# Joining gate and up of a feed-forward tile in one operation, and gating two tiles at a time

## The chip, the cores and the metric

The kernel runs on the 8 cores of one Trainium2 chip. It is one program, each core with its own share of the tokens and with no exchange between cores. The metric is the device time of the slowest core, in microseconds (us). Each core has five engines that run their own instruction streams and meet only at semaphores: TensorE (PE in the profile; PEld is its weight load) multiplies matrices out of SBUF into PSUM, VectorE (DVE), ScalarE (ACT) and GpSimd (POOL) do the elementwise work, and SyncE (SP) issues the transfers.

## The reference

One layer of a streaming encoder over 1024 prompt tokens and 64 sample tokens of width 1024: `h = x + W_out [attention]`, `y = h + SwiGLU(RMSNorm(h))`, then a last RMSNorm. The change lies in the feed-forward part alone:

```python
def _swiglu(h, g, w_gate, w_up, w_down):
    n = _rms_norm(h, g)
    dt = n.dtype
    return (jax.nn.silu(n @ w_gate.astype(dt)) * (n @ w_up.astype(dt))) @ w_down.astype(dt)
```

The hidden width is `D_FF = 2816`, which is 22 tiles of 128. All is in float32.

## The kernel before, in words

Each core owns 128 prompt tokens and 8 sample tokens (`TOK = 136`). Before the feed-forward stage it computes keys and values, the attention of its own tokens and the output projection; the feed-forward stage takes the last 110 us or so.

**Matrix products in three terms.** Every float32 weight is split into a high part (`ff_hi`, made by ScalarE, `high_part`, L1217) and the low part that is left (`ff_lo`, in bfloat16, made by VectorE as weight minus high part, `low_part`, L1373). The input is split in the same way. TensorE multiplies the high weight with both parts of the input side by side (272 columns, L1606) and the low weight with the input (136 columns, L1612). A bank of PSUM thus holds two halves of 136 columns, and VectorE adds them with a reduction that reads PSUM (`join`, L1383).

**Units.** The weights come in units of 128 x 1024: two for each tile f of the hidden width (unit 2f is gate, unit 2f+1 is up), 44 in all, and then 24 units of `w_down` (three for each of 8 output tiles, with 8, 8 and 6 blocks; the order of the first six is `DOWN_UNITS`). `ff_hi` and `ff_lo` have 6 places, so the split of a unit is made 6 units ahead of its use; ScalarE waits for TensorE to have used a place (`unit_used`). TensorE's results go around 6 banks.

**The order on each engine is written out by hand.** For tile f VectorE runs: `gate_join(f)`, the low part of the unit six further on, `up_join(f)`, another low part, `multiply(f-1)` (product of up and gated, L1401), `hidden_low(f-2)` (the low part of that product, L1406). GpSimd multiplies the joined gate by the tokens' 1/rms (`gate_in`, L1107), and then copies the product of the tile before to bfloat16 (`hidden_bf`, L1110). ScalarE runs the two high parts, `gate(f-1)` (Silu, L1223) and `hidden_high(f-2)` (L1227). TensorE's products with `w_down` read `hidden` tile by tile, its first units beginning before the last tiles are made.

All of VectorE's low parts, products and `hidden_low` read two tensors in SBUF; its joins read PSUM alone.

Of the kernel before, what the change touches and what calls it, by code (L numbers as in the profile page):

```python
# [26 lines left out]
P = 128  # L27
# [807 lines left out]
def attend_and_feed(nc, t, s):  # L835
# [53 lines left out]
    with ExitStack() as ctx:  # L889
# [3 lines left out]
        def sem(name):  # L893
            return ctx.enter_context(nc.semaphore(name))
# [10 lines left out]
        with ExitStack() as early:  # L905
# [14 lines left out]
        gate_in, up_in = sbuf("gate_in", [P, FF_SLOTS, TOK]), sbuf("up_in", [P, FF_SLOTS, TOK])  # L920
# [21 lines left out]
        row_done, gate_summed, gate_scaled, up_summed = (  # L942
            sem(n) for n in ("rstd_row_done", "gate_summed", "gate_scaled", "up_summed"))
# [60 lines left out]
        def ff_bank(n):  # L1004

            return 1 + n % FF_BANKS

        def wait_split(eng, i):

# [80 lines left out]
        @block.gpsimd  # L1090
        def _(pool):
            def to_rstd(x, ms_done, rstd_done, count=1):
                pool.wait_ge(ms_done, count)
                nc.gpsimd.tensor_tensor(x, x, t["neg_half"][0:x.shape[0], 0:x.shape[1]], ALU.pow).then_inc(rstd_done, 1)


            to_rstd(o_stats[:, 0, 1], head_ms, head_rstd)
            to_rstd(o_stats[0:OWN_S, 1, 1], head_ms, head_rstd, 2)

            to_rstd(ms[:], h_ms, h_rstd, 2)  # L1100
            for f in range(NF + 1):
                if f < NF:
                    if f == 0:
                        pool.wait_ge(row_done, 1)
                    pool.wait_ge(gate_summed, f + 1)
                    x = gate_in[:, f % FF_SLOTS]
                    nc.gpsimd.tensor_tensor(x, x, rstd_row[:], ALU.mult).then_inc(gate_scaled, 1)  # L1107
                if f >= 1:
                    pool.wait_ge(product_done, f)
                    nc.gpsimd.tensor_copy(hidden_bf[:, f - 1], product[:, (f - 1) % FF_SLOTS]).then_inc(hidden_bf_done, 1)  # L1110
            to_rstd(ms[:], y_ms, y_rstd, 2)
            pool.wait_ge(t["kv_stored"], 64)

        @block.scalar
        def _(act):
# [103 lines left out]
            def gate(f):  # L1219
                act.wait_ge(gate_scaled, f + 1)  # L1220
                if f >= FF_SLOTS:
                    act.wait_ge(product_done, f - FF_SLOTS + 1)
                nc.scalar.activation(gated[:, f % FF_SLOTS], gate_in[:, f % FF_SLOTS], ACT.Silu).then_inc(gate_done, 1)  # L1223

            def hidden_high(f):
                act.wait_ge(product_done, f + 1)
                nc.scalar.copy(hidden[:, f, 0:TOK], product[:, f % FF_SLOTS]).then_inc(hidden_hi_done, 1)  # L1227

            def y_square(j):

# [19 lines left out]

            for f in range(NF):
                next_high(U_FF + 2 * f)
                if f >= 1:
                    gate(f - 1)
                if f < NF - 1:
                    next_high(U_FF + 2 * f + 1)
                if f >= 2:
                    hidden_high(f - 2)
            gate(NF - 1)
            hidden_high(NF - 2)  # L1260
            hidden_high(NF - 1)
            next_high(U_DOWN - 1)
            for n, (j, part) in enumerate(DOWN_UNITS):
# [7 lines left out]
        def _(dve):  # L1271
# [111 lines left out]
                nc.vector.tensor_reduce(dst, ps[:, bank, 0:2 * TOK].rearrange("p (c n) -> p n c", n=TOK), AX.X,  # L1383
                                        ALU.add).then_inc(joined, 1)

            def gate_join(f):
                dve.wait_ge(unit_used, U_FF + 2 * f + 1)
                if f >= FF_SLOTS:
                    dve.wait_ge(gate_done, f - FF_SLOTS + 1)
                join(gate_in[:, f % FF_SLOTS], ff_bank(2 * f), gate_summed)  # L1390

            def up_join(f):
                dve.wait_ge(unit_used, U_FF + 2 * f + 2)
                join(up_in[:, f % FF_SLOTS], ff_bank(2 * f + 1), up_summed)

            def multiply(f):
                dve.wait_ge(gate_done, f + 1)
                dve.wait_ge(up_summed, f + 1)
                if f >= FF_SLOTS:
                    dve.wait_ge(hidden_bf_done, f - FF_SLOTS + 1)  # L1400
                nc.vector.tensor_tensor(product[:, f % FF_SLOTS], up_in[:, f % FF_SLOTS], gated[:, f % FF_SLOTS],  # L1401
                                        ALU.mult).then_inc(product_done, 1)

            def hidden_low(f):
                dve.wait_ge(hidden_hi_done, f + 1)
                nc.vector.tensor_tensor(hidden[:, f, TOK:], product[:, f % FF_SLOTS], hidden[:, f, 0:TOK].bitcast(F32),  # L1406
                                        ALU.subtract).then_inc(hidden_lo_done, 1)

            for j in range(KD):
                dve.wait_ge(unit_used, U_OUT + j + 1)  # L1410
# [11 lines left out]
                    low_part(split_no[i] + SPLIT)  # L1422

            for f in range(NF):
                gate_join(f)
                if f == 0:
                    tokens_ms(h_summed, h_ms)
                next_low(U_FF + 2 * f)
                if f == 0:
                    rstd_diagonals(h_rstd, h_diagonals)  # L1430
                if f == 1:
                    dve.wait_ge(h_spread, 1)
                    nc.vector.tensor_copy(rstd_row[:], ps[:, 0, 8:8 + TOK]).then_inc(row_done, 1)  # L1433
                up_join(f)
                if f < NF - 1:
                    next_low(U_FF + 2 * f + 1)
                if f >= 1:
                    multiply(f - 1)
                if f >= 2:
# [28 lines left out]
        def _(pe):  # L1468
# [164 lines left out]
            for f in range(NF):  # L1633
                for e in range(2):
                    i, bank = U_FF + 2 * f + e, ff_bank(2 * f + e)
                    if f >= 3:
                        pe.wait_ge(up_summed if e else gate_summed, f - 2)
                    unit_high(i, bank, hg, True, gained if f == e == 0 else nothing)
                    if f == e == 0:
                        pe.wait_ge(hg_bf_done, KD)  # L1640
                    unit_low(i, bank, hg_bf, True)
                    if f == e == 0:
                        token_sums(h_squared, h_added, h_summed)
                    if f == 1 and e == 0:
                        spread_rstd(h_diagonals, h_spread)
            for number, (j, part) in enumerate(DOWN_UNITS):
                i, bank, (a, n) = U_DOWN + number, ff_bank(2 * NF + j), DOWN_AT[part]
                if part == 0:
                    if j >= FF_BANKS:
                        pe.wait_ge(y_joined, j - FF_BANKS + 1)  # L1650
                    else:
                        f, e = divmod(2 * NF + j - FF_BANKS, 2)
                        pe.wait_ge(up_summed if e else gate_summed, f + 1)

                def hidden_made(e):
                    pe.wait_ge(hidden_lo_done, a + e + 1)

                unit_high(i, bank, hidden[:, a:a + n], part == 0, hidden_made if j == 0 else nothing)
                if j == 0:
                    pe.wait_ge(hidden_bf_done, a + n)  # L1660
# [128 lines left out]
```

## Time and profile before

| | |
|---|---|
| runs | 459.41, 461.88, 462.34 us; median 461.88 us |
| the profiled execution | 462.19 us, of which the slowest core's span (core 5) is 460.4 us |
| spans of the 8 cores | 452.7 to 460.4 us |
| TensorE busy over the span | 424.3 us (92%) |
| VectorE busy over the span | 247.5 us (54%) |
| feed-forward stage on core 5 | gate and up from 339.9 us, `w_down` from 414.3 us, last product before 451.1 us |

All stretches are on core 5, in us from the start of its span. Busy time of TensorE counts instructions that are in flight, so a busy TensorE is not one at its peak. On VectorE the record of an instruction overlaps the start of the next by some 0.09 us, so the pace is read from start to start.

### The profile page before, as it was taken

The page shows a single profiled execution, that of the slowest core. Times are in us where ns is not written, and L with a number is a line of the kernel's source. Part 1 is how long each engine was busy: PE and PEld are TensorE (multiplying, and loading weights), DVE is VectorE, ACT ScalarE, POOL GpSimd, SP SyncE. Part 2 cuts the span into 40 slices and gives each one's busy share as a digit, 9 for nine tenths or more (in the row PEclk, how much of TensorE's full clock was granted, in tenths as well). Part 3 has the DMA queues.
Part 4 walks back from the last instruction along what each step waited for, and adds up shares of the span by engine and source line. Part 5 has one row for each costly group of instructions (what it writes and reads, how often), then busy time and mean ns, then how long its engine had stood idle before and what let it go on. Part 6 is the DMA issues. An engine that isn't in the chain of part 4 may idle for free. (4 is left out here: it accounts for less than half of the span.)

```text
span 460.4 us, 7484 instructions; the slowest of 8 cores (452.7 to 460.4 us)
## 1 busy us (share of the span) xinstructions
PE 424.3 (92%) x3071; PEld 366.4 (80%) x3071; DVE 247.5 (54%) x421; ACT 189.5 (41%) x305; POOL 68.8 (15%) x74
## 2 busy tenths in 40 slices
PE   5896999999999999989999978857989999999993
PEld 5796999998887777657888546646989999997992
DVE  2599133450331800004000389867476999999994
ACT  3891002020110400035111377633666777776761
POOL 0368030000000100000000000000003455453000
PEclk9988999998999999999999999997978899999996
DMA  7961743456768806542000099951529999995001
GB/s 159 321 233 54 266 140 93 138 172 194 227 192 286 172 0 217 197 136 91 1 0 0 1 269 322 326 203 46 183 67 310 354 331 306 280 283 178 1 1 48
DMA packets 26657, 78.26 MB, mean 170 GB/s; under 512 B 2816, under 2 KB 5632, under 8 KB 26496
## 3 DMA queue, kind: packets, MB, share of 16 engines
q1 hardware_dynamic: 26176, 76.22, 53.5%
q0 software_dynamic: 448, 1.57, 0.9%
q8 instruction: 24, 0.39, 0.3%
q14 instruction: 9, 0.07, 0.1%
HBM read 75.66 MB, written 2.13 MB: 169 GB/s over the span
## 5 line engine op out<-in xcount | busy, mean ns | idle before, releaser
L643 PE MATMUL ps<-xg_hi,w_hi 128*128 128x364 f32 (+1 forms) x192 | 68.6, 357 | 9.3 <-DVE kT L472 4.1
L644 PE MATMUL ps<-xg_lo,w_hi 128*128 128x364 f32 (+1 forms) x192 | 65.5, 341 | 0.0
L1606 PE MATMUL ps<-hg,ff_hi 128*128 128x272 f32 x352 | 57.6, 308 | 1.2 <-DVE hg L1378 1.2
L814 PE MATMUL ps<-w_hi,xg_hi 128*128 128x512 f32 (+1 forms) x144 | 57.6, 400 | 0.0
L816 PE MATMUL ps<-w_hi,xg_lo 128*128 128x512 f32 (+1 forms) x144 | 56.3, 391 | 0.0
L815 PE MATMUL ps<-w_lo,xg_hi 128*128 128x512 f32 (+1 forms) x144 | 56.2, 390 | 0.0
L643 PEld LDWEIGHTS ps<-xg_hi,w_hi 128*128 128x128 f32 x192 | 38.4, 200 | 15.3 <-issue 5.1
L1606 PEld LDWEIGHTS ps<-hg,ff_hi 128*128 128x128 f32 x352 | 48.9, 199 | 1.5 <-DVE hg L1378 1.4
L438 DVE TENSOR_TENSOR w_lo<-ring_a,w_hi 128x1024 fp32r<-128x1024 f32 (+1 forms) x16 | 21.3, 1339 | 51.8 <-ACT w_hi L306 51.8
L646 PE MATMUL ps<-xg_hi,w_lo 128*128 128x364 f32 (+1 forms) x192 | 43.9, 339 | 0.0
L644 PEld LDWEIGHTS ps<-xg_lo,w_hi 128*128 128x128 f32 x192 | 38.7, 202 | 0.0
L646 PEld LDWEIGHTS ps<-xg_hi,w_lo 128*128 128x128 f32 x192 | 34.9, 199 | 0.0
L306 ACT CAST w_hi<-ring_a 128x1024 fp32r<-128x1024 f32 (+1 forms) x16 | 15.9, 1006 | 43.8 <-PE ps L646 43.2
L814 PEld LDWEIGHTS ps<-w_hi,xg_hi 128*128 128x128 f32 (+1 forms) x144 | 26.2, 182 | 9.4 <-issue 3.2
L1373 DVE TENSOR_TENSOR ff_lo<-kT,ff_hi 128x1024 bf16<-128x1024 f32 (+1 forms) x27 | 31.9, 1189 | 1.1 <-ACT ff_hi L1217 1.1
L1373 DVE TENSOR_TENSOR ff_lo<-v,ff_hi 128x1024 bf16<-128x1024 f32 (+1 forms) x27 | 31.7, 1189 | 1.6 <-ACT ff_hi L1217 1.5
L816 PEld LDWEIGHTS ps<-w_hi,xg_lo 128*128 128x128 f32 (+1 forms) x144 | 26.2, 182 | 6.8
L815 PEld LDWEIGHTS ps<-w_lo,xg_hi 128*128 128x128 f32 (+1 forms) x144 | 26.2, 182 | 6.1
L1107 POOL TENSOR_TENSOR gate_in<-gate_in,rstd_row 128x136 f32<-128x136 f32 x22 | 28.4, 1293 | 10.7 <-DVE rstd_row L1433 5.4
L1606 PE MATMUL ps<-hidden,ff_hi 128*128 128x272 f32 x176 | 28.9, 302 | 1.1 <-DVE ff_lo L1373 0.8
L1612 PE MATMUL ps<-hg_bf,ff_lo 128*128 128x136 bf16 x352 | 29.9, 231 | 0.0
L335 ACT ACTIVATE v<-ps,rstd_col 128x512 f32<-128x512 f32 (+1 forms) x18 | 11.9, 688 | 43.3 <-PE ps L816 41.5
(177 smaller groups left out, 672.6 us busy)
## 6 DMA issues: line engine op xcount, KB each, us to landing
v<-in_w_gu SPq DMA_DIRECT2D x18, 512.0 KB, 7.4
v<-in_k_cache SPq DMA_DIRECT2D x16, 512.0 KB, 5.7
v<-in_v_cache SPq DMA_DIRECT2D x16, 512.0 KB, 6.2
kT<-in_w_gu SPq DMA_DIRECT2D x16, 512.0 KB, 11.3
ring_a<-in_w_kv SPq DMA_DIRECT2D x14, 512.0 KB, 6.1
ring_a<-in_w_gu SPq DMA_DIRECT2D x10, 512.0 KB, 7.5
v<-in_w_q SPq DMA_DIRECT2D x8, 512.0 KB, 5.7
kT<-in_w_down SPq DMA_DIRECT2D x8, 512.0 KB, 5.7
```

The lines of the kernel that those rows point to most:

```text
L306: nc.scalar.copy(w_hi[:, i % WSLOTS, rest(i)], ring_a[:, i % RAW, rest(i)]).then_inc(w_hi_done, 1)
L438: nc.vector.tensor_tensor(w_lo[:, i % WSLOTS, rest(i)], ring_a[:, i % RAW, rest(i)], w_hi[:, i % WSLOTS, rest(i)].bitcast(F32), ALU.subtra ...
L643: nc.tensor.matmul(out, w[0], xg_hi[:, k, a:a + n], start=(k == 0), stop=False)
L644: nc.tensor.matmul(out, w[0], xg_lo[:, k, a:a + n], start=False, stop=False)
L646: last = nc.tensor.matmul(ps[:, 3 * (u % 2) + c, 0:n], w[1], xg_hi[:, k, a:a + n], start=False, stop=(k == KD - 1))
L814: nc.tensor.matmul(out, x[0], w[0], start=(k == 0), stop=False)
L815: nc.tensor.matmul(out, x[0], w[1], start=False, stop=False)
L816: last = nc.tensor.matmul(out, x[1], w[0], start=False, stop=(k == KD - 1))
L1107: nc.gpsimd.tensor_tensor(x, x, rstd_row[:], ALU.mult).then_inc(gate_scaled, 1)
L1373: nc.vector.tensor_tensor(halves(split(ff_lo, i)), stored(i), halves(split(ff_hi, i).bitcast(F32)), ALU.subtract).then_inc(ff_lo_done, 1)
L1606: nc.tensor.matmul(ps[:, bank, 0:2 * TOK], w[:, e], x[:, e], start=(begins and e == 0), stop=False)
L1612: last = nc.tensor.matmul(ps[:, bank, 0:TOK], w[:, e], x[:, e], start=False, stop=(ends and e == w.shape[1] - 1))
```

## The change

Gate and up of tile f lie in neighbouring banks, and one reduction over both (`join_pair`) now takes the place of `gate_join` and `up_join`; it stands where `up_join` stood. `multiply`, `gate`, `hidden_high`, `hidden_low` and GpSimd's copy take a pair of tiles (g = tiles 2g and 2g+1) in one instruction of 272 columns: `gate(g)` and `multiply(g)` run in the tile 2g+2, `hidden_high(g)` and `hidden_low(g)` in the tile 2g+3. GpSimd still scales each tile's gate by itself and copies after every second tile. One semaphore, `summed`, stands for both joins, and TensorE waits for it before it reuses a bank. After the last tile the one remaining low part (and high part) comes before the last pair instead of after it.

```diff
-            for f in range(NF + 1):
-                if f < NF:
...
-                if f >= 1:
-                    pool.wait_ge(product_done, f)
-                    nc.gpsimd.tensor_copy(hidden_bf[:, f - 1], product[:, (f - 1) % FF_SLOTS]).then_inc(hidden_bf_done, 1)
+            for g in range(NF // 2 + 1):
+                if g < NF // 2:
+                    for f in (2 * g, 2 * g + 1):
...
+                        pool.wait_ge(summed, f + 1)
+                        x = gate_up[:, f % FF_SLOTS, 0]
+                        nc.gpsimd.tensor_tensor(x, x, rstd_row[:], ALU.mult).then_inc(gate_scaled, 1)
+                if g >= 1:
+                    pool.wait_ge(product_done, g)
+                    nc.gpsimd.tensor_copy(hidden_bf[:, 2 * g - 2:2 * g], product[:, pair_slots(g - 1)]).then_inc(hidden_bf_done, 1)
...
+            def gate(g):
+                act.wait_ge(gate_scaled, 2 * g + 2)
...
+                nc.scalar.activation(gated[:, pair_slots(g)], gate_up[:, pair_slots(g), 0], ACT.Silu).then_inc(gate_done, 1)
...
-            def gate_join(f):
-                dve.wait_ge(unit_used, U_FF + 2 * f + 1)
...
-            def up_join(f):
...
+            def join_pair(f):
+
+                b = ff_bank(2 * f)
+                dve.wait_ge(unit_used, U_FF + 2 * f + 2)
                 if f >= FF_SLOTS:
...
+                nc.vector.tensor_reduce(gate_up[:, f % FF_SLOTS], ps[:, b:b + 2, 0:2 * TOK].rearrange("p b (c n) -> p b n c", n=TOK),
+                                        AX.X, ALU.add).then_inc(summed, 1)
...
             for f in range(NF):
-                gate_join(f)
...
                 next_low(U_FF + 2 * f)
...
-                up_join(f)
+                join_pair(f)
                 if f < NF - 1:
                     next_low(U_FF + 2 * f + 1)
-                if f >= 1:
-                    multiply(f - 1)
-                if f >= 2:
-                    hidden_low(f - 2)
-            multiply(NF - 1)
-            hidden_low(NF - 2)
-            hidden_low(NF - 1)
+                if f >= 2 and f % 2 == 0:
+                    multiply(f // 2 - 1)
+                if f >= 3 and f % 2:
+                    hidden_low(f // 2 - 1)
             next_low(U_DOWN - 1)
+            multiply(NF // 2 - 1)
+            hidden_low(NF // 2 - 1)
...
                     if f >= 3:
-                        pe.wait_ge(up_summed if e else gate_summed, f - 2)
+                        pe.wait_ge(summed, f - 2)
```

**VectorE in the middle of the stage.** One tile before (`gate_in` and `up_in` are the joins, `ff_lo` the low parts of the weights, `hidden` the low part of a product):

```order
L1383 TENSOR_REDUCE gate_in<-ps 128x136 [waits gate_done,unit_used]
L1373 TENSOR_TENSOR ff_lo<-kT,ff_hi 128x1024 [waits ff_hi_done]
L1383 TENSOR_REDUCE up_in<-ps 128x136 [waits unit_used]
L1373 TENSOR_TENSOR ff_lo<-ring_a,ff_hi 128x1024 [waits ff_hi_done]
L1401 TENSOR_TENSOR product<-up_in,gated 128x136 [waits up_summed,gate_done]
L1406 TENSOR_TENSOR hidden<-product,hidden 128x136 [waits hidden_hi_done]
```

and two tiles now, from an odd tile's join on:

```order
L1397 TENSOR_REDUCE gate_up<-ps 128x272 [waits gate_done,unit_used]
L1378 TENSOR_TENSOR ff_lo<-kT,ff_hi 128x1024 [waits ff_hi_done]
L1410 TENSOR_TENSOR hidden<-product,hidden 128x2x136 [waits hidden_hi_done]
L1378 TENSOR_TENSOR ff_lo<-kT,ff_hi 128x1024 [waits ff_hi_done]
L1397 TENSOR_REDUCE gate_up<-ps 128x272 [waits gate_done,unit_used]
L1378 TENSOR_TENSOR ff_lo<-ring_a,ff_hi 128x1024 [waits ff_hi_done]
L1405 TENSOR_TENSOR product<-gate_up,gated 128x272 [waits gate_up_summed,gate_done]
L1378 TENSOR_TENSOR ff_lo<-v,ff_hi 128x1024 [waits ff_hi_done]
```

Before, the low part behind `gate_in` was followed by the join `up_in`, which reads PSUM; now the low part behind a join is followed by `hidden` or `product`, and that by another low part, so that two or three operations with two inputs in SBUF stand in a row.

**VectorE at the end of the gate and up tiles.** Before, from the last tile's `gate_join` on:

```order
L1383 TENSOR_REDUCE gate_in<-ps 128x136 [waits gate_done,unit_used]
L1373 TENSOR_TENSOR ff_lo<-ring_a,ff_hi 128x768 [waits ff_hi_done]
L1383 TENSOR_REDUCE up_in<-ps 128x136 [waits unit_used]
L1401 TENSOR_TENSOR product<-up_in,gated 128x136 [waits hidden_bf_done,up_summed,gate_done]
L1406 TENSOR_TENSOR hidden<-product,hidden 128x136 [waits hidden_hi_done]
L1401 TENSOR_TENSOR product<-up_in,gated 128x136 [waits hidden_bf_done,up_summed,gate_done]
L1406 TENSOR_TENSOR hidden<-product,hidden 128x136 [waits hidden_hi_done] x2
L1373 TENSOR_TENSOR ff_lo<-kT,ff_hi 128x768 [waits ff_hi_done]
```

and now:

```order
L1378 TENSOR_TENSOR ff_lo<-ring_a,ff_hi 128x768 [waits ff_hi_done]
L1397 TENSOR_REDUCE gate_up<-ps 128x272 [waits gate_done,unit_used]
L1410 TENSOR_TENSOR hidden<-product,hidden 128x2x136 [waits hidden_hi_done]
L1378 TENSOR_TENSOR ff_lo<-kT,ff_hi 128x768 [waits ff_hi_done]
L1405 TENSOR_TENSOR product<-gate_up,gated 128x272 [waits hidden_bf_done,gate_up_summed,gate_done]
L1410 TENSOR_TENSOR hidden<-product,hidden 128x2x136 [waits hidden_hi_done]
```

The last low part of the stage moved ahead of the last product, and both tiles of the last pair wait for the second one's join.

## Rows read from the trace of the kernel before

**Rows 1.** The head of the page.

```profile
span 460.4 us, 7484 instructions; the slowest of 8 cores (452.7 to 460.4 us)
```

**Rows 2.** Windows: us; busy of PE, PEld, DVE, ACT, POOL; granted clock; DMA; GB/s.

```profile
354.00:421.40 67.40, 67.23 (x676) 64.44 (x674) 67.40 (x122) 49.86 (x81) 33.63 (x41) 0.96 0.97 308
344.40:346.30 1.90, 1.90 (x9) 1.84 (x9) 1.36 (x3) 0.19 (x1) 1.42 (x1) 0.50 1.05 319
```

**Rows 3.** Timeline of VectorE, one tile: start, us, engine, line, operation, out<-in, shapes.

```profile
388.87 0.44 DVE L1383 TENSOR_REDUCE gate_in<-ps 128x136 f32<-128x272 f32 x1
389.22 1.22 DVE L1373 TENSOR_TENSOR ff_lo<-v,ff_hi 128x1024 bf16<-128x1024 f32 x1
390.35 0.44 DVE L1383 TENSOR_REDUCE up_in<-ps 128x136 f32<-128x272 f32 x1
390.70 1.22 DVE L1373 TENSOR_TENSOR ff_lo<-v,ff_hi 128x1024 bf16<-128x1024 f32 x1
391.83 0.30 DVE L1401 TENSOR_TENSOR product<-up_in,gated 128x136 f32<-128x136 f32 x1
392.04 0.30 DVE L1406 TENSOR_TENSOR hidden<-product,hidden 128x136 fp32r<-128x136 f32 x1
```

**Rows 4.** Timeline of VectorE where the gate and up tiles begin.

```profile
351.68 0.43 DVE L1383 TENSOR_REDUCE up_in<-ps 128x136 f32<-128x272 f32 x1
353.64 1.23 DVE L1373 TENSOR_TENSOR ff_lo<-v,ff_hi 128x1024 bf16<-128x1024 f32 x1 [1.53 <-ACT ff_hi L1217]
...
358.38 0.43 DVE L1383 TENSOR_REDUCE gate_in<-ps 128x136 f32<-128x272 f32 x1
```

**Rows 5.** Timeline of VectorE from the last tile's gate join on.

```profile
419.36 0.44 DVE L1383 TENSOR_REDUCE gate_in<-ps 128x136 f32<-128x272 f32 x1
419.71 0.95 DVE L1373 TENSOR_TENSOR ff_lo<-ring_a,ff_hi 128x768 bf16<-128x768 f32 x1
420.57 0.44 DVE L1383 TENSOR_REDUCE up_in<-ps 128x136 f32<-128x272 f32 x1
...
421.38 0.36 DVE L1401 TENSOR_TENSOR product<-up_in,gated 128x136 f32<-128x136 f32 x1
```

**Rows 6.** Timeline of TensorE, the first units of w_down and the seventh.

```profile
414.25 1.23 PE L1606 MATMUL ps<-hidden,ff_hi 128*128 128x272 f32 x8
415.78 1.26 PE L1606 MATMUL ps<-hidden,ff_hi 128*128 128x272 f32 x8
...
425.16 1.11 PE L1606 MATMUL ps<-hidden,ff_hi 128*128 128x272 f32 x7
```

**Rows 7.** Timeline of GpSimd in the gate and up tiles.

```profile
352.28 0.47 POOL L1107 TENSOR_TENSOR gate_in<-gate_in,rstd_row 128x136 f32<-128x136 f32 x1
...
388.81 0.30 POOL L1110 CAST hidden_bf<-product 128x136 bf16<-128x136 f32 x1 [1.42 <-DVE product L1401]
389.39 1.39 POOL L1107 TENSOR_TENSOR gate_in<-gate_in,rstd_row 128x136 f32<-128x136 f32 x1 [0.28 <-DVE gate_in L1383]
...
421.28 0.30 POOL L1110 CAST hidden_bf<-product 128x136 bf16<-128x136 f32 x1 [0.29 <-DVE product L1401]
```

**Rows 8.** Timeline of VectorE near the kernel's start, operations with two SBUF inputs.

```profile
30.48 1.28 DVE L458 TENSOR_TENSOR kT<-kT 128x1088 f32<-128x1088 f32 x1
31.68 1.34 DVE L451 SCALAR_TENSOR_TENSOR xg_lo<-v,gain,xg_hi 128x1088 fp32r<-128x1088 f32 x1
32.95 3.61 DVE L458 TENSOR_TENSOR kT<-kT 128x1088 f32<-128x1088 f32 x1
```

**Rows 9.** Timeline of GpSimd in the same stretch.

```profile
31.84 3.57 POOL L270 TENSOR_TENSOR kT<-kT 128x1088 f32<-128x1088 f32 x1 [3.70 <-DVE kT L458]
```

**Rows 10.** Timeline of ScalarE: the table load before the first Silu, and one Silu.

```profile
350.32 1.28 ACT L1223 ACT_TABLE_LOAD   x1
...
390.81 0.32 ACT L1223 ACTIVATE gated<-gate_in 128x136 f32<-128x136 f32 x1 [0.77 <-POOL gate_in L1107]
```

**Rows 11.** Timeline of TensorE in the window of clock 0.50.

```profile
344.40 2.16 PE L1606 MATMUL ps<-hg,ff_hi 128*128 128x272 f32 x8
```

More of the change, by code:

```diff
@@ L941, in attend_and_feed @@
         ff_hi_done, ff_lo_done = sem("ff_hi_done"), sem("ff_lo_done")
-        row_done, gate_summed, gate_scaled, up_summed = (
-            sem(n) for n in ("rstd_row_done", "gate_summed", "gate_scaled", "up_summed"))
+        row_done, summed, gate_scaled = sem("rstd_row_done"), sem("gate_up_summed"), sem("gate_scaled")
         h_added, h_diagonals, h_spread = sem("h_added"), sem("h_diagonals"), sem("h_spread")
@@ L1006, in ff_bank, with pair_slots @@
             return 1 + n % FF_BANKS
+        assert NF % 2 == 0 and FF_SLOTS == 4
+        def pair_slots(g):
+            return slice(2 * g % FF_SLOTS, 2 * g % FF_SLOTS + 2)
         def wait_split(eng, i):
@@ L1217, in high_part, with hidden_high @@
                     nc.scalar.copy(halves(split(ff_hi, i)), stored(i)).then_inc(ff_hi_done, 1)
[L1219 to L1227, printed above, removed]
+            def gate(g):
+                act.wait_ge(gate_scaled, 2 * g + 2)
+                if g >= 2:
+                    act.wait_ge(product_done, g - 1)
+                nc.scalar.activation(gated[:, pair_slots(g)], gate_up[:, pair_slots(g), 0], ACT.Silu).then_inc(gate_done, 1)
+            def hidden_high(g):
+                act.wait_ge(product_done, g + 1)
+                nc.scalar.copy(hidden[:, 2 * g:2 * g + 2, 0:TOK], product[:, pair_slots(g)]).then_inc(hidden_hi_done, 1)
             def y_square(j):
@@ L1252, in _ @@
                 next_high(U_FF + 2 * f)
-                if f >= 1:
-                    gate(f - 1)
+                if f >= 2 and f % 2 == 0:
+                    gate(f // 2 - 1)
                 if f < NF - 1:
                     next_high(U_FF + 2 * f + 1)
-                if f >= 2:
[L1258 to L1261, printed above, removed]
+                if f >= 3 and f % 2:
+                    hidden_high(f // 2 - 1)
             next_high(U_DOWN - 1)
+            gate(NF // 2 - 1)
+            hidden_high(NF // 2 - 1)
             for n, (j, part) in enumerate(DOWN_UNITS):
@@ L1384, in join, with multiply, hidden_low @@
                                         ALU.add).then_inc(joined, 1)
-            def gate_join(f):
-                dve.wait_ge(unit_used, U_FF + 2 * f + 1)
+            def join_pair(f):
+                b = ff_bank(2 * f)
+                dve.wait_ge(unit_used, U_FF + 2 * f + 2)
                 if f >= FF_SLOTS:
-                    dve.wait_ge(gate_done, f - FF_SLOTS + 1)
-                join(gate_in[:, f % FF_SLOTS], ff_bank(2 * f), gate_summed)
-            def up_join(f):
[L1393 to L1401, printed above, removed]
+                    dve.wait_ge(gate_done, f // 2 - 1)
+                nc.vector.tensor_reduce(gate_up[:, f % FF_SLOTS], ps[:, b:b + 2, 0:2 * TOK].rearrange("p b (c n) -> p b n c", n=TOK),
+                                        AX.X, ALU.add).then_inc(summed, 1)
+            def multiply(g):
+                dve.wait_ge(gate_done, g + 1)
+                dve.wait_ge(summed, 2 * g + 2)
+                if g >= 2:
+                    dve.wait_ge(hidden_bf_done, g - 1)
+                nc.vector.tensor_tensor(product[:, pair_slots(g)], gate_up[:, pair_slots(g), 1], gated[:, pair_slots(g)],
                                         ALU.mult).then_inc(product_done, 1)
[L1404 to L1407, printed above, removed]
+            def hidden_low(g):
+                dve.wait_ge(hidden_hi_done, g + 1)
+                nc.vector.tensor_tensor(hidden[:, 2 * g:2 * g + 2, TOK:], product[:, pair_slots(g)],
+                                        hidden[:, 2 * g:2 * g + 2, 0:TOK].bitcast(F32), ALU.subtract).then_inc(hidden_lo_done, 1)
             for j in range(KD):
@@ L1433, in _ @@
                     nc.vector.tensor_copy(rstd_row[:], ps[:, 0, 8:8 + TOK]).then_inc(row_done, 1)
-                up_join(f)
+                join_pair(f)
                 if f < NF - 1:
                     next_low(U_FF + 2 * f + 1)
-                if f >= 1:
-                    multiply(f - 1)
-                if f >= 2:
-                    hidden_low(f - 2)
-            multiply(NF - 1)
-            hidden_low(NF - 2)
-            hidden_low(NF - 1)
+                if f >= 2 and f % 2 == 0:
+                    multiply(f // 2 - 1)
+                if f >= 3 and f % 2:
+                    hidden_low(f // 2 - 1)
             next_low(U_DOWN - 1)
+            multiply(NF // 2 - 1)
+            hidden_low(NF // 2 - 1)
             for n, (j, part) in enumerate(DOWN_UNITS):
@@ L1652, in _ @@
                         f, e = divmod(2 * NF + j - FF_BANKS, 2)
-                        pe.wait_ge(up_summed if e else gate_summed, f + 1)
+                        pe.wait_ge(summed, f + 1)
                 def hidden_made(e):
-                    pe.wait_ge(hidden_lo_done, a + e + 1)
+                    pe.wait_ge(hidden_lo_done, (a + e) // 2 + 1)
                 unit_high(i, bank, hidden[:, a:a + n], part == 0, hidden_made if j == 0 else nothing)
                 if j == 0:
-                    pe.wait_ge(hidden_bf_done, a + n)
+                    pe.wait_ge(hidden_bf_done, (a + n) // 2)
                 unit_low(i, bank, hidden_bf[:, a:a + n], part == len(DOWN_AT) - 1)
```

9 lines of the change are left out of this document (3 added, 6 removed).

## The prediction

> **What bounds the kernel now.** I read the windows first: in the gate and up tiles VectorE is busy for 67.4 us of 67.4, while TensorE has the clock at 0.96 [rows 2]. Both look full, so the timelines have to say which one ends last. On VectorE one tile is six operations back to back, with spacings of 0.35, 1.13, 0.35, 1.13, 0.21 and, for the last, 0.21 as well: 3.38 us [rows 3]. From the gate join of tile 3 at 358.38 to that of tile 21 at 419.36 there are 18 tiles in 60.98 us [rows 4, 5], so 3.39 each: VectorE never stops. TensorE takes 1.53 us for a unit at full clock [rows 6], 3.06 for a tile, and is the faster one. It stays busy only because it began behind; its debt comes due at the end. Six units from 414.25 should take 4 x 1.53 + 2 x 1.15 (two have six blocks instead of eight) = 8.4 us; the seventh unit began at 425.16, after 10.9 [rows 6]. So TensorE lost 2.5 us waiting for VectorE's low parts and for `hidden`. **VectorE's pace in the gate and up tiles sets when `w_down` can go on**, and a tenth of a us per tile counts 18 times and more. After that point TensorE has the path to the end.
>
> **What the change takes from VectorE.** The spacings lie on one line: 0.21 us for 136 elements and 1.13 for 1024 give 1.04 ns per element and 0.07 us per instruction; a join that reads 272 then comes to 0.35, as in the row [rows 3]. So a double join is 544 x 1.04 ns + 0.07 = 0.635 us and a product or `hidden_low` of two tiles 0.35. Two tiles now need 4 x 1.13 + 2 x 0.635 + 2 x 0.35 = 6.49 us instead of 6.78: 0.29 less. Bounds: the double join saves nothing (0.70), or all of its 0.07.
>
> The Trainium skill (VectorE: DVE Perf Modes, The TRN2 errata) gives a fixed cost of 120 cycles at 0.96 GHz for an operation that reads PSUM and 58 for one that reads SBUF; by that, an estimate, two tiles would save 2 x 0.125 + 2 x 0.06 = 0.37 us, and the sum below would be 0.9 us lower. The join's spacing of 0.35 us, of which 0.28 is its elements, does not show such a cost.
>
> **What the change adds: GpSimd now stands in VectorE's way.** GpSimd's product of 136 columns took 0.47 us while VectorE was idle, and 1.39 us in the middle of the tiles [rows 7]. It began at 389.39, after VectorE's low part had begun (389.22), and ended at 390.78, 0.43 us after the join that follows had begun (390.35) [rows 3, 7]: it stood still for the low part and ran under the join, which reads PSUM only. That cost VectorE nothing. What it costs when the next operation also reads two tensors in SBUF, the start of the kernel shows. GpSimd's sum begins at 31.84 under a VectorE operation that ends its turn at 32.95, and ends at 35.41; the VectorE operation that begins at 32.95 takes 3.61 us where the same one takes 1.28 alone [rows 8, 9]. So GpSimd, which waited, had the next turn, and VectorE lost 2.33 of the 2.46 us that GpSimd ran: all but 0.13.
>
> The Trainium skill (SBUF — State Buffer, Who interferes with whom) says the same as a rule: an operation of VectorE with two inputs in SBUF and one of GpSimd that reads SBUF exclude each other for a whole instruction, and a reduction of PSUM does not take part. The trace agrees, with 1.39 against 0.47 us and 3.61 against 1.28. The rule speaks against this change, since it moves the join away from behind the low part.
>
> In the new order the low part after a join is followed by `hidden_low` (odd tiles) or `multiply` (even tiles), and after an odd tile by one more low part. Per two tiles, then:
> - GpSimd's two products, each 0.43 us in turn: VectorE loses 0.43 - 0.13 = 0.30 twice, 0.60. Bounds: 0 (the first rival) and 0.43 each; I take 0.30, the kinds being those of [rows 8, 9].
> - GpSimd's copy of two tiles comes right behind the odd tile's product, and VectorE has given `hidden_low` its turn in between; so the copy delays the low part after it. A copy of one tile ended at 389.11 (388.81 + 0.30), 0.24 us after VectorE had gone from a `hidden_low` to the join of 388.87 [rows 3, 7]; two tiles take between 0.24 and 0.48, I take 0.35, so 0.22 is lost. That copies count too shows at 421.38: the product there took 0.36 instead of 0.30 us while the copy of 421.28 ran to 421.58 [rows 3, 5, 7].
>
> Two tiles: 6.49 + 0.60 + 0.22 = **7.31 us against 6.78**. Nine pairs, tiles 3 to 20: 65.8 against 61.0, **+4.8 us**.
>
> **Ahead of it.** VectorE waits 1.53 us at 353.64 for a high part [rows 4], because ScalarE stands at the first Silu with its table load of 1.28 us [rows 10]. Now the first Silu comes a tile later: the low part follows the join of 351.68 at 352.3, the next is held by GpSimd to some 354.9, the join of tile 2 ends at 355.5, and there VectorE waits for table, Silu and high part until about 356.25; low part and first product end at 357.8. Tile 3 begins 0.6 us earlier than the 358.38 of before: **-0.6** (0 to -1).
>
> **Behind it.** Before, 5.8 us pass from the last gate join (419.36) to the seventh unit (425.16) [rows 5, 6]. Now, from the same place: low part 0.86 and join 0.635 (1.50); `hidden_low` 0.35 (1.85); GpSimd's product 0.43, under which the last low part waits: 0.86 + 0.30 (3.0); Silu of two tiles, 0.32 and somewhat more, lies beside it [rows 10]; the product, with the copy before it, 0.22 + 0.35 + 0.09 to its end (3.7); ScalarE's high part of two tiles about 0.43 (4.1); `hidden_low` 0.44 (4.6); TensorE's last two tiles, the low blocks and one more unit 0.28 + 0.32 + 1.15 (6.35). So **+0.6**. Moving the last low part forward costs nothing of its own: before, it held up the sixth unit; now it lies in the wait for GpSimd.
>
> **What costs nothing.** ScalarE has 49.9 busy us of 67.4 [rows 2] and per pair two Silus and two high parts of products become one of each; its next high part is due at VectorE about 0.8 us after the new Silu allows it. TensorE's wait for both joins of a tile before it reuses the gate bank comes one low part later than before; while VectorE sets the pace this only decides where TensorE waits. No transfer, weight load or matmul is added.
>
> **Sum.** -0.6 + 4.8 + 0.6 = +4.8 us. Against the profiled execution's own 462.19 us (1.8 us outside its span of 460.4 [rows 1]) that is 467.0; the median of the runs, 461.88, lies 0.3 below it. Forecast: **467.0 us**. Within the forecast the copy's bounds (0.11 to 0.35 lost) move it by -1.0 to +1.2, the join's by +1.3, the start's by -0.4 to +0.6, GpSimd's turn at its upper bound by +2.3: 464.5 to 469.5 with some of it at once. The chance of this case is 0.64. A measurement of this kernel tells about 1% (4.6 us) from no change, so the forecast lies just beyond that edge.
>
> **Rivals.**
> 1. *GpSimd's turn costs VectorE nothing*, for instance since short operations slip past it. VectorE then runs at 6.49 per pair: 9 pairs 58.4, -2.6, and -0.6 at the start; TensorE can give back no more than its 2.5 us of waiting: **459.7 us**. For it: the few hundredths at 421.38 are all that a short operation shows. Against: [rows 8, 9]. It decides at 2d + c = 0.29 us per pair (d the loss per product, c per copy): below that the change is not slower. Chance 0.14.
> 2. *GpSimd loses every turn* until the next join. Then the odd tile's product ends 3.67 us after the start of its join instead of 2.2, Silu and high part follow to 5.1, and the low part that VectorE would reach at 3.9 waits 1.2: 7.7 per pair, **470.5 us**. Against it: in [rows 8, 9] GpSimd had its turn at once. Chance 0.07.
> 3. *The clock falls* while TensorE waits some 2 us for the last `hidden`. In the window after its wait for hg the granted clock was 0.50, that is 1.2 GHz, and eight matmuls took 2.16 us instead of 1.23 [rows 2, 6, 11]; with the rest of that stretch about 1.5 us more: **468.5 us**. Against it: the wait at the same place before left the matmuls at 1.11 for seven [rows 6]. Chance 0.10.
> 4. *The double join is no cheaper*, or dearer, across two banks: 0.14 per pair, **468.6 us**. Chance 0.05.
>
> **Range and chances.** 463.8 to 470.2 us leaves out the first rival, a part of the second, and the outer ends. Faster by over 1% (below 457.3) would take more than the first rival has: 0.03. Within 1%: the first rival and the lower two fifths of the forecast, 0.37. Slower by over 1% (above 466.5): 0.60.
>
> **What would show it.** After the change VectorE's spacing from join to join should be about 3.65 us; `hidden_low` and `multiply` of two tiles should take some 0.74 us, not 0.44; GpSimd's product should stay at 1.39; the low part behind `hidden_low` should be longer than the others by 0.2; TensorE should wait for low parts or joins from about 390 us on. If `multiply` and `hidden_low` take 0.44, the first rival holds; if GpSimd's product in odd tiles takes over 2 us and ScalarE holds up VectorE, the second. The prediction is wrong above all if GpSimd's turn is shorter in this place than the 0.43 us that it takes under a join.

## The result and the profile after

The median after the change is 466.95 us, against 460.64 us for the kernel before in the same comparison; the ratio is 1.0129, with a 95% interval of 1.0078 to 1.0181. The forecast was 467.0 us. The change makes the kernel slower by 1.3%. One run after the change, of 481.55 us, was in a slower state, in which one half of the cores has a mean clock of 0.91; such runs are left out of the ratio (a median of 466.59 against 460.64 us without this one) and of every time below. The profiled execution took 466.59 us.

```profile
span 464.8 us, 7387 instructions; the slowest of 8 cores (456.9 to 464.8 us)
```

This head of the page answers [rows 1]: 97 instructions fewer, and 4.4 us more on the slowest core. The timeline of VectorE (core 0; start, us, engine, line, operation, out<-in, shapes) shows two tiles, for [rows 3]:

```profile
362.86 0.71 DVE L1397 TENSOR_REDUCE gate_up<-ps 128x272 f32<-128x544 f32 x1
363.49 1.21 DVE L1378 TENSOR_TENSOR ff_lo<-v,ff_hi 128x1024 bf16<-128x1024 f32 x1
364.62 0.71 DVE L1410 TENSOR_TENSOR hidden<-product,hidden 128x272 fp32r<-128x272 f32 x1
365.26 1.43 DVE L1378 TENSOR_TENSOR ff_lo<-v,ff_hi 128x1024 bf16<-128x1024 f32 x1
366.61 0.71 DVE L1397 TENSOR_REDUCE gate_up<-ps 128x272 f32<-128x544 f32 x1
367.25 1.21 DVE L1378 TENSOR_TENSOR ff_lo<-v,ff_hi 128x1024 bf16<-128x1024 f32 x1
368.38 0.71 DVE L1405 TENSOR_TENSOR product<-gate_up,gated 128x272 f32<-128x272 f32 x1
369.01 1.21 DVE L1378 TENSOR_TENSOR ff_lo<-v,ff_hi 128x1024 bf16<-128x1024 f32 x1
370.14 0.71 DVE L1397 TENSOR_REDUCE gate_up<-ps 128x272 f32<-128x544 f32 x1
```

From join to join over two tiles it is 370.14 - 362.86 = 7.28 us, where [rows 4, 5] have 2 x 3.39. The first product of the stage, at a moment when GpSimd has nothing ready, shows what the 0.71 contains; it stands in the same timeline some 9 us earlier:

```profile
352.94 1.23 DVE L1378 TENSOR_TENSOR ff_lo<-v,ff_hi 128x1024 bf16<-128x1024 f32 x1 [0.74 <-ACT ff_hi L1223]
354.08 0.43 DVE L1405 TENSOR_TENSOR product<-gate_up,gated 128x272 f32<-128x272 f32 x1
```

So a product or `hidden_low` of two tiles is 0.43 us by itself and 0.71 in the steady state. The timeline of GpSimd in the same stretch (for [rows 7]) has the other side:

```profile
363.65 1.39 POOL L1113 TENSOR_TENSOR gate_up<-gate_up,rstd_row 128x136 f32<-128x136 f32 x1 [2.15 <-DVE gate_up L1397]
364.99 0.62 POOL L1116 CAST hidden_bf<-product 128x272 bf16<-128x272 f32 x1
```

GpSimd's product begins under the low part of 363.49, stands until that has ended at about 364.6, and runs to 365.04. VectorE's `hidden_low` of 364.62 is the operation that pays: 0.28 us. The copy behind it ends at 365.61, 0.35 us after `hidden_low` has given way to the low part of 365.26; that one takes 1.43 instead of 1.21.

The timeline of TensorE shows where it waits: for joins, from 381.96 on, 0.45 and 0.23 us in turn. Two of these waits:

```profile
385.50 1.27 PE L1608 MATMUL ps<-hg,ff_hi 128*128 128x272 f32 x8 [0.23 <-DVE gate_up L1397]
389.25 1.01 PE L1608 MATMUL ps<-hg,ff_hi 128*128 128x272 f32 x6 [0.46 <-DVE gate_up L1397]
```

And it shows the end of the stage, for [rows 6], here on core 0, the slowest, with the window around it (us; busy of the five engines; granted clock; DMA share; GB/s):

```profile
424.65 0.82 PE L1608 MATMUL ps<-hidden,ff_hi 128*128 128x272 f32 x2 [2.12 <-DVE hidden L1410]
425.28 0.91 PE L1614 MATMUL ps<-hidden_bf,ff_lo 128*128 128x136 bf16 x6
425.93 1.71 PE L1608 MATMUL ps<-hidden,ff_hi 128*128 128x272 f32 x6
...
428.10 2.16 PE L1608 MATMUL ps<-hidden,ff_hi 128*128 128x272 f32 x8
```
```profile
420.00:432.00 12.00, 9.46 (x65) 8.54 (x64) 10.87 (x16) 7.53 (x11) 2.10 (x3) 0.72 0.07 26
```

The same place on core 3, after the same wait:

```profile
423.78 0.52 PE L1608 MATMUL ps<-hidden,ff_hi 128*128 128x272 f32 x2 [2.12 <-DVE hidden L1410]
424.14 0.53 PE L1614 MATMUL ps<-hidden_bf,ff_lo 128*128 128x136 bf16 x6
424.47 1.00 PE L1608 MATMUL ps<-hidden,ff_hi 128*128 128x272 f32 x6
```

On core 0 TensorE came out of the wait at the lower level of its clock (1.2 GHz), as in [rows 11]; on core 3 at the upper one. It fell on two of the eight cores, 0 and 7, though all eight waited 2.11 to 2.12 us.

To compare kernels without that, I take from every core the time from VectorE's last low part of `hg`, which opens the stage, to TensorE's seventh unit of `w_down`; "undisturbed" are the cores whose stretch no lower clock lengthened. (On core 0 before, 0.81 was granted from 357.3 to 362.6 us, and the stretch is that of cores 2 and 3.)

| kernel | undisturbed | the other cores |
|---|---|---|
| before | 81.3 (cores 0, 2, 3) | 82.0 to 84.3 |
| after | 86.05 (cores 1 to 6) | 86.8, 87.6 |

On undisturbed cores that is +4.75 us, where the sum had +4.8.

### The profile page after: what moved, and what is told of

It is laid out like the page before. It is cut to its first block and busy times, and to the rows that moved or that the text cites. A ratio compares the mean times of both kernels' runs of the same rounds, so it can differ in the third digit from the quotient of the medians.

```text
span 464.8 us, 7387 instructions; the slowest of 8 cores (456.9 to 464.8 us)
## 1 busy us (share of the span) xinstructions
PE 420.9 (91%) x3071; PEld 362.0 (78%) x3071; DVE 253.2 (54%) x377; ACT 185.4 (40%) x283; POOL 69.2 (15%) x63
## 5 line engine op out<-in xcount | busy, mean ns | idle before, releaser
L643 PE MATMUL ps<-xg_hi,w_hi 128*128 128x364 f32 (+1 forms) x192 | 67.5, 352 | 11.6 <-DVE kT L472 4.7
L1608 PE MATMUL ps<-hg,ff_hi 128*128 128x272 f32 x352 | 55.5, 299 | 4.5 <-DVE gate_up L1397 3.2
L1608 PEld LDWEIGHTS ps<-hg,ff_hi 128*128 128x128 f32 x352 | 46.4, 189 | 6.5 <-DVE gate_up L1397 4.9
L1113 POOL TENSOR_TENSOR gate_up<-gate_up,rstd_row 128x136 f32<-128x136 f32 x22 | 27.9, 1269 | 44.5 <-DVE gate_up L1397 40.8
L1608 PE MATMUL ps<-hidden,ff_hi 128*128 128x272 f32 x176 | 30.6, 316 | 2.8 <-DVE hidden L1410 2.5
L1378 DVE TENSOR_TENSOR ff_lo<-kT,ff_hi 128x1024 bf16<-128x1024 f32 (+1 forms) x27 | 33.0, 1227 | 0.0
L1614 PE MATMUL ps<-hg_bf,ff_lo 128*128 128x136 bf16 x352 | 28.5, 224 | 0.0
```

The costliest lines, as they stand in the source:

```text
L643: nc.tensor.matmul(out, w[0], xg_hi[:, k, a:a + n], start=(k == 0), stop=False)
L1378: nc.vector.tensor_tensor(halves(split(ff_lo, i)), stored(i), halves(split(ff_hi, i).bitcast(F32)), ALU.subtract).then_inc(ff_lo_done, 1)
L1608: nc.tensor.matmul(ps[:, bank, 0:2 * TOK], w[:, e], x[:, e], start=(begins and e == 0), stop=False)
L1614: last = nc.tensor.matmul(ps[:, bank, 0:TOK], w[:, e], x[:, e], start=False, stop=(ends and e == w.shape[1] - 1))
```

## The experiments

Two theories. **The moved join**: GpSimd takes its turn as before, but VectorE now has a two-input operation there instead of a join. **The pairs**: the larger operations themselves, or their new layout, cost the time. The first four kernels ran on a chip where the kernel before took 457.60 us, with one run each to go by. A single time carries the clock that the slowest core happened to get, so the stretch on undisturbed cores is what I compare.

**GpSimd's product left out.** The gating in the tiles is then without its factor; ScalarE waits for the joins.

```diff
-                    for f in (2 * g, 2 * g + 1):
...
-                        nc.gpsimd.tensor_tensor(x, x, rstd_row[:], ALU.mult).then_inc(gate_scaled, 1)
+                    pass
...
-                act.wait_ge(gate_scaled, 2 * g + 2)
+                act.wait_ge(summed, 2 * g + 2)
```

> The changed kernel without GpSimd's product (the gate is not multiplied by 1/rms, so a part of the computation is left out); ScalarE's Silu waits for the joins themselves. Compared by the stretch on each core from VectorE's last operation on hg to TensorE's seventh unit of w_down, where the clock did not fall: 81.3 us before the change, 86.05 us after it. Theory (GpSimd's turns hold VectorE up): product and hidden_low of two tiles fall from 0.71 to 0.44 us, two tiles take 6.49 us instead of 7.29, VectorE is no longer the limit, and the stretch comes to about 79 us (TensorE's own time), some 2 us under the kernel before. Rival (operations on two tiles are slow in themselves, by their layout): they stay at 0.71 and the stretch at 86.

It took 457.14 us; the stretch is 78.5 us on seven cores (81.7 on core 2, which had the lower clock at the opening). VectorE and GpSimd on core 4 (timelines):

```profile
381.30 1.23 DVE L1373 TENSOR_TENSOR ff_lo<-v,ff_hi 128x1024 bf16<-128x1024 f32 x1
382.43 0.73 DVE L1392 TENSOR_REDUCE gate_up<-ps 128x272 f32<-128x544 f32 x1
383.07 1.23 DVE L1373 TENSOR_TENSOR ff_lo<-v,ff_hi 128x1024 bf16<-128x1024 f32 x1
384.20 0.45 DVE L1400 TENSOR_TENSOR product<-gate_up,gated 128x272 f32<-128x272 f32 x1
384.55 1.24 DVE L1373 TENSOR_TENSOR ff_lo<-v,ff_hi 128x1024 bf16<-128x1024 f32 x1
385.69 0.73 DVE L1392 TENSOR_REDUCE gate_up<-ps 128x272 f32<-128x544 f32 x1
```
```profile
384.71 1.35 POOL L1111 CAST hidden_bf<-product 128x272 bf16<-128x272 f32 x1 [5.16 <-DVE product L1400]
```

With the layout unchanged the product is back at 0.45 us, and two tiles take 6.51 us (joins at 382.43 and 385.69, two per pair, 3.26 apart). GpSimd's copy is still there, but now stands for the low part of 384.55 and runs under the join of 385.69, which loses nothing. The theory of the layout falls. The expectation was 79 us.

**The copy on ScalarE.**

```diff
-                if g >= 1:
-                    pool.wait_ge(product_done, g)
-                    nc.gpsimd.tensor_copy(hidden_bf[:, 2 * g - 2:2 * g], product[:, pair_slots(g - 1)]).then_inc(hidden_bf_done, 1)
...
+                nc.scalar.copy(hidden_bf[:, 2 * g:2 * g + 2], product[:, pair_slots(g)]).then_inc(hidden_bf_done, 1)
```

> The changed kernel with the bfloat16 copy of the product on ScalarE instead of GpSimd. Theory: the low part behind hidden_low falls from 1.43 to 1.22 us, two tiles take 7.08 instead of 7.29 us, the stretch 84.0 instead of 86.05. Product and hidden_low stay at 0.71, since GpSimd's products still take their turns. Rival (only the products matter): 86.

It took 463.77 us. On core 4:

```profile
381.43 0.71 DVE L1408 TENSOR_TENSOR hidden<-product,hidden 128x272 fp32r<-128x272 f32 x1
382.06 1.21 DVE L1376 TENSOR_TENSOR ff_lo<-v,ff_hi 128x1024 bf16<-128x1024 f32 x1
```

The low part behind `hidden_low` is at 1.21 again, so the 0.22 was the copy's; `hidden_low` keeps its 0.71, which is the product's. Two tiles take 7.07 us. The stretch is 84.5 us on the best core, half a us more than expected. There TensorE waited 1.91 us for the last `hidden` and then ran at the lower clock: from the last unit before the end of the stretch to that end it took 1.78 us, where core 3 of the changed kernel has 1.18 (424.47 to 425.65). Without these 0.60 it is 83.9.

**Pairs without the double join.** Two single joins per tile, each in its place of before; `gate_join` and `up_join` are those of before, writing into `gate_up`.

```diff
             for f in range(NF):
+                gate_join(f)
...
                 next_low(U_FF + 2 * f)
...
-                join_pair(f)
+                up_join(f)
```

> Pairs of tiles as in the change, but gate and up joined apart and at the places of the kernel before (a join stands behind the low part). Theory: GpSimd's product has its turn under the up join again, so the product of two tiles takes 0.44 us; the copy still holds hidden_low or a low part by about 0.2 us; two tiles take 6.62 + 0.2 = 6.85 us, the stretch about 81.5 to 82 (before 81.3, after 86.05). Rival (pairing is what costs): product 0.71, stretch 85 or more.

The stretch is 81.88 us on three cores, near the 81.3 of before. (The run took 462.71 us, since core 6, the slowest, had the lower clock at the opening and again at the end: its stretch is 85.5.) On core 4:

```profile
380.05 0.43 DVE L1389 TENSOR_REDUCE gate_up<-ps 128x136 f32<-128x272 f32 x1
380.40 1.22 DVE L1379 TENSOR_TENSOR ff_lo<-kT,ff_hi 128x1024 bf16<-128x1024 f32 x1
381.53 0.43 DVE L1389 TENSOR_REDUCE gate_up<-ps 128x136 f32<-128x272 f32 x1
381.88 1.22 DVE L1379 TENSOR_TENSOR ff_lo<-v,ff_hi 128x1024 bf16<-128x1024 f32 x1
383.01 0.65 DVE L1412 TENSOR_TENSOR hidden<-product,hidden 128x272 fp32r<-128x272 f32 x1
...
386.55 0.43 DVE L1407 TENSOR_TENSOR product<-gate_up,gated 128x272 f32<-128x272 f32 x1
```

The product is at 0.43, since GpSimd's turn falls on a join again; only `hidden_low` is held, by the copy of two tiles. Two tiles take 6.85 us, as expected. Pairs cost next to nothing; so the loss must come with the double join.

**The double join without pairs.** Products, Silu, `hidden_low` and copies of one tile, as before; shown against the changed kernel.

```diff
                 join_pair(f)
...
-                if f >= 2 and f % 2 == 0:
-                    multiply(f // 2 - 1)
-                if f >= 3 and f % 2:
-                    hidden_low(f // 2 - 1)
+                if f >= 1:
+                    multiply(f - 1)
+                if f >= 2:
+                    hidden_low(f - 2)
```

> The double join at the place of the up join, everything else tile by tile as before. Theory: every low part behind a join is followed by the product, which waits for GpSimd's turn (0.57 to 0.60 us instead of 0.30), and the copy holds the low part after hidden_low by 0.1; a tile takes about 3.70 us instead of 3.39, two tiles 7.4, the stretch about 87. Rival (the double join is a gain by itself and pairing is what costs): 3.32 us per tile, stretch 80.5.

It took 467.48 us. On core 4:

```profile
380.26 0.57 DVE L1399 TENSOR_TENSOR product<-gate_up,gated 128x136 f32<-128x136 f32 x1
380.75 0.29 DVE L1404 TENSOR_TENSOR hidden<-product,hidden 128x136 fp32r<-128x136 f32 x1
380.96 1.31 DVE L1372 TENSOR_TENSOR ff_lo<-kT,ff_hi 128x1024 bf16<-128x1024 f32 x1
382.20 0.71 DVE L1391 TENSOR_REDUCE gate_up<-ps 128x272 f32<-128x544 f32 x1
```

The product of one tile takes 0.57 us instead of the 0.30 of [rows 3], the low part behind it 1.31: 3.71 us a tile, as expected. GpSimd's product, begun under the low part before it, holds it up:

```profile
379.28 1.39 POOL L1106 TENSOR_TENSOR gate_up<-gate_up,rstd_row 128x136 f32<-128x136 f32 x1 [1.79 <-DVE gate_up L1391]
```

The join itself goes by in 0.63 us. The double join is what loses the time, and by where it stands, not by its own length. The stretch, 88.67 us on all cores, is 1.7 us above the expectation. Some 1.0 of that is the lower clock at the end, on every core, behind three waits of TensorE (on core 3 the last unit of the stretch takes 2.18 us for the 1.18 of the changed kernel). Of the rest, 0.2 lies at the beginning, where tile 3 starts 14.7 us after the opening and before the change 14.5, and 0.1 in the pace; the remaining 0.4 I put down to the waits at the end, and no run takes it apart.

**GpSimd's turn put back under a join.** Double joins and pairs stay. GpSimd multiplies two tiles at once, after the odd tile's join; what follows there on VectorE is a low part, and behind it the even tile's join. ScalarE makes the copy, as in the second experiment, and both high parts of a tile ahead of the Silu; `hidden_low` comes a tile later, ahead of the product.

```diff
-                        nc.gpsimd.tensor_tensor(x, x, rstd_row[:], ALU.mult).then_inc(gate_scaled, 1)
+                x = gate_up[:, pair_slots(g), 0]
+                nc.gpsimd.tensor_tensor(x, x, rstd_row[:].unsqueeze(1).to_broadcast([P, 2, TOK]), ALU.mult) \
+                    .then_inc(gate_scaled, 1)
...
                 next_low(U_FF + 2 * f)
...
-                join_pair(f)
-                if f < NF - 1:
+                if f % 2:
                     next_low(U_FF + 2 * f + 1)
...
+                    join_pair(f)
+                else:
+                    join_pair(f)
+                    next_low(U_FF + 2 * f + 1)
+                    if f >= 4:
+                        hidden_low(f // 2 - 2)
+                    if f >= 2:
+                        multiply(f // 2 - 1)
```

> Double joins and pairs stay, but GpSimd's turn is put back under a join. GpSimd takes one product for two tiles, after the odd tile's join; VectorE goes on with a low part, under which GpSimd waits, and then with the even tile's join, which reads PSUM only. The copies of two tiles are ScalarE's. Theory (the loss was the moved join): product and hidden_low 0.43 to 0.44 us, low parts 1.21, joins 0.71 as recorded, two tiles 6.49 to 6.55 us instead of 7.28; the stretch from VectorE's last gained low part to TensorE's seventh unit of w_down 79 to 80.5 us against 86.05 after the change and 81.3 before; the whole about 2 us under the time before. First rival (a GpSimd product of two tiles outlasts the join and holds the low part behind it): that low part 1.4 us or more, two tiles 6.8, stretch 82 or more, no better than before. Second rival (the double joins and pairs themselves cost the time): product and hidden_low stay at 0.71, stretch about 86.

The median is 459.76 us, against 458.43 us for the kernel before in the same comparison; the ratio is 1.0009, interval 0.9986 to 1.0031: the loss is gone, the expected gain didn't come. On core 3, VectorE, then GpSimd:

```profile
366.07 1.21 DVE L1373 TENSOR_TENSOR ff_lo<-ring_a,ff_hi 128x1024 bf16<-128x1024 f32 x1
367.21 0.71 DVE L1392 TENSOR_REDUCE gate_up<-ps 128x272 f32<-128x544 f32 x1
367.84 1.21 DVE L1373 TENSOR_TENSOR ff_lo<-ring_a,ff_hi 128x1024 bf16<-128x1024 f32 x1
368.98 0.71 DVE L1392 TENSOR_REDUCE gate_up<-ps 128x272 f32<-128x544 f32 x1
369.61 1.21 DVE L1373 TENSOR_TENSOR ff_lo<-kT,ff_hi 128x1024 bf16<-128x1024 f32 x1
370.74 0.43 DVE L1405 TENSOR_TENSOR hidden<-product,hidden 128x272 fp32r<-128x272 f32 x1
371.10 0.43 DVE L1400 TENSOR_TENSOR product<-gate_up,gated 128x272 f32<-128x272 f32 x1
```
```profile
368.00 1.68 POOL L1111 TENSOR_TENSOR gate_up<-gate_up,rstd_row 128x272 f32<-128x272 f32 x1 [4.83 <-DVE gate_up L1392]
```

This part came as the theory has it. GpSimd stands for the low part of 367.84 and runs under the join of 368.98, to 369.68; every operation of VectorE has its undisturbed length, and two tiles take 6.51 us (`hidden_low` to `hidden_low`, 370.74 to 377.25). Both rivals fall. But the stretch is 80.3 to 81.4 us instead of the expected 79 to 80.5: 80.3 on the two cores that kept the upper clock, up to 81.4 on the others. The time gains nothing. TensorE on core 3 shows why:

```profile
416.06 0.70 PE L1607 MATMUL ps<-hidden,ff_hi 128*128 128x272 f32 x2 [2.08 <-DVE hidden L1405]
416.56 0.90 PE L1613 MATMUL ps<-hidden_bf,ff_lo 128*128 128x136 bf16 x6
417.21 1.71 PE L1607 MATMUL ps<-hidden,ff_hi 128*128 128x272 f32 x6
```

With VectorE faster, TensorE stopped waiting in the tiles and stood for the last pair instead, whose join, GpSimd product, Silu, product and two halves come one after the other; then, on six cores of eight, it ran at the lower clock.

**Other work in that wait**, in two kernels: the last arrangement, and the kernel before. In both, TensorE does the blocks of hidden tiles 0 to 15 for three output tiles of `w_down`, not two, before it needs the last tiles. In the first the last join also goes ahead of the last two low parts, and one more high part ahead of the last Silu; in the second one low part goes ahead of the last products and two high parts ahead of the last Silu.

```diff
-    DOWN_UNITS = [(0, 0), (0, 1), (1, 0), (1, 1), (0, 2), (1, 2)]
-    DOWN_UNITS += [(j, part) for j in range(2, KD) for part in range(len(DOWN_AT))]
+    DOWN_UNITS = [(j, part) for j in range(3) for part in range(2)] + [(j, 2) for j in range(3)]
+    DOWN_UNITS += [(j, part) for j in range(3, KD) for part in range(len(DOWN_AT))]
```

> The previous arrangement (GpSimd's product of two tiles under a join) with another order at the end of the stage: w_down's blocks for hidden tiles 0 to 15 are done for three output tiles, not two, ahead of the blocks for tiles 16 to 21; the last join goes ahead of the last two low parts of the gate and up weights, and ScalarE makes the seventh w_down unit's high part ahead of the last Silu. Theory (the 6.5 us per pair stay and the gain was eaten at the end, where TensorE stood 2.08 us for the last hidden and then ran at the lower clock, 0.90 us for six low blocks instead of 0.53 and 1.71 for six high ones instead of 1.00): TensorE now has two more units, 3.1 us, to do in that wait; it waits under 0.5 us there, the clock stays at its upper level on all cores, and the kernel is 2.5 to 3.5 us (0.6 to 0.8%) faster than before. Rival (the remainder is set by something else, such as the loading of w_down): the wait goes but the end comes no earlier, within 0.3% of before.

> The kernel before, single joins and single tiles, with the same order of w_down's units and its last low part ahead of the last products. It tells how much of that gain the order gives without the change. Theory: VectorE still needs 3.39 us a tile and TensorE comes to w_down as late as before, but its 2.5 us of waiting there shrink to 0.5 to 1: 1.5 to 2 us (0.3 to 0.45%) faster than before, and about 1 us or more behind the rearranged changed kernel. Rival (all of the gain is the order, VectorE's pace counts for nothing): level with the rearranged changed kernel within 0.15%.

The first has a ratio to the kernel before of 0.9939 (0.9905 to 0.9973), 2.8 us; the second of 0.9959 (0.9933 to 0.9986), 1.9 us. The medians are 456.45 and 457.70 us, and 458.56 for the kernel before. TensorE in the first, core 3:

```profile
416.83 1.02 PE L1612 MATMUL ps<-hidden,ff_hi 128*128 128x272 f32 x6 [0.38 <-DVE ff_lo L1376]
417.69 0.53 PE L1618 MATMUL ps<-hidden_bf,ff_lo 128*128 128x136 bf16 x6
418.03 1.00 PE L1612 MATMUL ps<-hidden,ff_hi 128*128 128x272 f32 x6
```

The wait is 0.38 us, and no core of either kernel shows the lower clock there. In the second, core 3's first six units take 10.49 us (409.33 to 419.82), 1.3 more than 6 x 1.53, where 0.5 to 1 was expected. The first kernel's rival, that something else sets the end, falls: its gain is 0.6%, though the interval reaches down to 0.3%. From the opening of the stage to the seventh unit the first kernel needs 78.98 us and the second 80.85, so VectorE's pace is worth 1.87 us there. From there to the end the first took 0.37 us longer (35.12 against 34.75, mean of the cores). The second kernel's rival, that the order gives all of the gain, falls too: the medians are 1.25 us apart, and six of the first's eight runs lie under 456.8 us, of the second's twelve one.

How much the order gives alone the times don't settle: 1.9 of 2.8 us by the ratios, 0.9 of 2.1 by the medians. In the profiled executions, from the opening to the end of the core's span, the undisturbed cores before take 116.0 to 116.2 us, the second kernel 115.6 and the first 114.1 (means of the cores): 0.5 for the order and 1.5 for the faster VectorE.

## Why the prediction came out as it did

- **VectorE's pace sets when `w_down` can go on**: held. Without GpSimd's product the pace fell from 7.28 to 6.51 us per pair, and the stretch by 7.5 us.
- **What the change saves** (6.49 us for two tiles): 6.51 measured wherever GpSimd was out of the way. The double join has a spacing of 0.63 to 0.64 us, less than two single ones (0.70), so the fourth rival (a join no cheaper) is out.
- **GpSimd's turn**, 0.30 us lost per product and 0.22 for the copy: 0.28 and 0.22. Pair 7.28 instead of 7.31; nine pairs 65.6 against 61.0, +4.6 instead of +4.8. The first rival (0.44 us) and the second (GpSimd's product over 2 us) are out. The Trainium skill (SBUF — State Buffer, Who interferes with whom) has it that a VectorE operation with two SBUF inputs contends with a GpSimd one that reads SBUF, and a reduction never does: the runs agree, with 0.71 against 0.43 us for the first kind and 0.71 either way for the joins, whether GpSimd is idle or running.
- **Ahead of it**, -0.6: tile 3 begins 0.57 us earlier on undisturbed cores, and VectorE's wait for the high part is 0.74 us where the text had 0.75.
- **Behind it**, +0.6: +0.7.
- **Where TensorE waits**: put at "low parts or joins from about 390 us on"; it was joins alone, from 381.96 on core 0 and from 377.2 on core 4, the first.
- **The clock** (the third rival, given 0.10 and 1.5 us): this step of the forecast failed, which left the fall out of its sum. TensorE did wait 2.12 us, and on two of eight cores the clock fell, among them the slowest one. It cost 2.7 us there: 1.54 in the stretch and 1.19 in the seventh unit, which took 2.73 us (428.10 to 430.83) instead of 1.54. The reason given against it, the same place before with a wait that did no harm, compared unlike waits: before, TensorE's 2.5 us were in several pieces, the longest 0.63 us (ahead of the matmuls at 423.86 on core 5). Whether that is what spared the clock isn't shown, since with the double join alone the longest piece is 0.70 us and the clock fell on all eight cores. The row of before:

```profile
423.86 1.02 PE L1606 MATMUL ps<-hidden,ff_hi 128*128 128x272 f32 x6 [0.63 <-DVE ff_lo L1373]
```

- **The base of the sum**: also wrong, and the total hides it. The sum started from core 5 of the profiled execution, which carried a lower clock of its own at the start of the stage [rows 11]: its stretch is 83.12 us against the 81.3 of undisturbed cores, and the 1.8 us are all there at tile 3. The change does not add to that, so core 5's stretch itself grew by 2.9 us, not 4.8.
- **The total** met the measurement by luck. From core 5 before to core 0 after, the slowest of each profile, the stage opens 1.5 us earlier (342.04, 340.51), the stretch is 4.5 longer (83.12, 87.59: +4.75 for the pace and its ends, -1.8 for the clock before, +1.5 for the clock after), and what follows is 1.5 longer (35.19, 36.69, of which 1.19 is the clock): 4.4 in all, where the sum had 4.8. The comparison itself shows 5.9 us by its ratio. The forecast of 467.0 met the median because the kernel before took 460.64 us there, and not the 461.88 that the forecast knew.

So the mechanism and the terms of VectorE's pace are shown by the runs; that the total came within 0.1 us is an accident of two clock falls, of when the stage opened, and of the runs that make the medians.

## What to carry to other kernels

When operations are merged, list what each merged one stood behind: a join that reads PSUM alone was the place where GpSimd ran free, and with it moved GpSimd's turns cost 0.8 us per pair (0.56 for two products, 0.22 for the copy) while the merge saved 0.3. Read a stretch on all cores before one core's span becomes the base of a sum. When the engine that sets the pace gets faster, look at what the next one stands for at the end of the stage; here the merge with GpSimd's turn put back gained nothing until TensorE had other blocks to do in that wait.

## What the runs showed of the hardware beyond what was expected

- GpSimd had its turn at the end of the VectorE operation that held it, in every row read here, whether it asked with a product or a copy. What VectorE's next operation lost was 0.28 us for a product of 136 columns, 0.22 for the copy of 272 and 0.10 for a copy of 136. A GpSimd product of 272 columns ran 0.70 us (368.98 to 369.68) beside a join, and neither the join (0.71 us) nor the low part behind it (1.21) took longer.
- Nearly the same wait of TensorE was followed by the lower clock on some cores and not on others: 2.12 us on two of eight, 2.08 on six of eight, 1.90 to 1.92 (copy on ScalarE) on seven, 1.62 to 1.85 (pairs alone) on four; after 1.23 us (no GpSimd product) and 0.38 us on none. With the double join alone it followed on all eight, after waits of 0.7 us at most. What decides between cores stays open.
